# Forgetting attention: the keys' gate sums move from the exponential's bias into the score product

**Trace summary.** One profiled execution on the slowest core, in us unless ns is written; L12 is line 12 of the kernel. 1 busy time (PEld: TensorE's weight loads), 2 busy tenths in 40 slices (PEclk: granted clock), 3 DMA queues, 4 the chain that ended last, 5 costly groups with the idle time before them and its releaser, 6 DMA issues.

```text
span 3992.3 us, 60073 instructions; the slowest of 8 cores (3965.4 to 3992.3 us)
## 1 busy us (share of the span) xinstructions
PE 3521.8 (88%) x19128; PEld 1667.9 (42%) x19128; DVE 1466.2 (37%) x2505; ACT 1827.9 (46%) x3192; POOL 839.5 (21%) x1084
## 2 busy tenths in 40 slices
PE   3898999988788989999949989999969888899996
PEld 1553444433344434444425534444424444344442
DVE  4663531422433335123136636214233332441312
ACT  2666431321589873212126764313217889532220
POOL 1463221213100013112125623112130000121211
PEclk9897999998899999999979979999979999999998
DMA  6343054543100013456464421545421002054654
GB/s 183 71 83 60 14 77 66 72 81 57 14 14 12 15 22 53 67 100 126 66 156 81 89 45 27 72 69 75 65 37 17 14 12 33 1 75 66 109 79 87
DMA packets 138413, 245.83 MB, mean 62 GB/s; under 512 B 19328, under 2 KB 21376, under 8 KB 138112
## 3 DMA queue, kind: packets, MB, share of 16 engines
q0 software_dynamic: 94176, 171.48, 29.6%
q1 hardware_dynamic: 43936, 70.50, 6.1%
HBM read 368.17 MB, written 19.92 MB: 97 GB/s over the span
## 4 chain that ended last, share of the span: by engine, by line
PE 74%; ACT 6%; issue 6%; DVE 6%; DMA 5%; POOL 2%; SPq 1%; ACTq 0%; DVEq 0%; POOLq 0%
PE pb L1093 22%; PE pb L1083 21%; PE pb L859 9%; PE pb L1070 5%; PE pb L1033 4%; PE pb L1046 3%; ACT scrB L1235 2%; DMA mixT_s<-scrF 2%; PE pb L1023 2%; PE pb L886 2%; PE pb L942 1%; DVE hT_s L1397 1%; DVE scrF L1409 1%; ACT rl_s L1192 1%; DMA wr_s<-wall 1%
## 5 line engine op out<-in xcount | busy, mean ns | idle before, releaser
L1083 PE MATMUL pb<-hT_s,wr_s 128*128 128x512 bf16 x4096 | 910.2, 386 | 10.1 <-ACT scrB L1346 5.2
L1615 POOL DMA_DIRECT2D wr_s<-wall x575 | 308.1, 536 | 2115.5 <-PE pb L1093 819.9
L1083 PEld LDWEIGHTS pb<-hT_s,wr_s 128*128 128x128 bf16 x4096 | 405.2, 99 | 512.7 <-issue 64.1
L1346 ACT ACTIVATE scrB<-pb 128x512 bf16<-128x512 f32 x512 | 304.7, 597 | 590.7 <-PE pb L1083 576.8
L1235 ACT ACTIVATE scrB<-pb,small_s 128x512 bf16<-128x512 f32 x960 | 526.9, 632 | 51.3 <-PE pb L1049 22.2
L1093 PE MATMUL pb<-mixT_s,wr_s 128*128 128x512 bf16 x2048 | 475.5, 387 | 0.0
L1093 PE MATMUL pb<-u2hi_s,wr_s 128*128 128x512 bf16 x2048 | 455.0, 379 | 1.4 <-DMA wr_s<-wall 1.3
L1070 PE MATMUL pb<-scrB,u2hi_s 128*128 128x512 bf16 x960 | 330.9, 347 | 79.3 <-ACT scrB L1235 66.0
L1352 ACT ACTIVATE scrB<-pb 128x512 bf16<-128x512 f32 x128 | 76.4, 597 | 700.1 <-DVE hT_s L1600 700.1
L1600 DVE CAST hT_s<-pb 128x512 bf16<-128x512 f32 x128 | 82.5, 686 | 840.3 <-PE pb L1093 840.3
L1093 PEld LDWEIGHTS pb<-mixT_s,wr_s 128*128 128x128 bf16 x2048 | 203.8, 100 | 251.7 <-issue 21.4
(11 more groups left out here) (179 smaller groups left out, 4140.8 us busy)
## 6 DMA issues: line engine op xcount, KB each, us to landing
wr_s<-wall POOLq DMA_DIRECT2D x575, 256.0 KB, 4.0
mixT_s<-scrF SPq DMA_DIRECT2D x192, 128.0 KB, 2.4
outT<-scrF SPq DMA_DIRECT2D x64, 256.0 KB, 3.2
u2hi_s<-wall POOLq DMA_DIRECT2D x63, 256.0 KB, 5.9
xT_s<-xT SPq DMA_DIRECT2D x4, 2048.0 KB, 23.6
xT_s<-xT SPq DMA_DIRECT2D x32, 256.0 KB, 5.8
mixT_s<-wall POOLq DMA_DIRECT2D x16, 256.0 KB, 8.5
u2hi_s<-rtab SPq DMA_DIRECT2D x32, 128.0 KB, 4.2
```

The lines of the kernel that those rows point to most:

```text
L1083: ins = pe.matmul(pb[:], lhsT=wu[:, k, :], rhs=hT[:, k, bsl(b)], start=k == 0, stop=k == 7)
L1346: act.activation(out=r[:], in_=at("up", *k)[:], func=AF.Relu).then_inc(*M.at("relu", tuple(k)))
L1615: pool.dma_start(out=buf[slot], in_=wall_d[wall_idx[unit]]).then_inc(*M.at(f"w_{slot}", n, 16))
```

**Old kernel.**

| what | us |
|---|---|
| time, median of 3 | 3986.78 |
| time of the profiled execution | 3993.81 |
| span of its slowest core (core 3) | 3992.3 |
| TensorE busy over the span | 3521.8 (88%) |
| ScalarE busy | 1827.9 (46%) |
| VectorE busy | 1466.2 (37%) |
| GpSimd busy | 839.5 (21%) |
| entry of the attention, 960 to 1010: TensorE busy; granted clock | 22.39; 0.69 |
| the same, 1010 to 1060 | 38.87; 0.80 |
| attention stream, 1180 to 1240: TensorE, ScalarE busy; granted clock | 53.18, 54.19; 1.00 |
| longest wait of TensorE at the entry (a norm's sum, L886) | 14.9 |
| the two gate sums on TensorE (L1002, L1004), on the chain of waits | 0.33 + 0.33 |

**Task.**

```python
log_f = jax.nn.log_sigmoid(f_logit + b_forget)            # (B, S, H), 12 heads of 64
c = jnp.cumsum(log_f, axis=1).transpose(0, 2, 1)          # (B, H, S)
...
s = jnp.einsum('bhqd,bhkd->bhqk', qb, kh).astype(jnp.float32) * scale     # scale = 64 ** -0.5
s = s + cb[..., None] - c[:, :, None, :]                  # + c of the query, - c of the key
s = jnp.where(causal, s, -jnp.inf)
p = jax.nn.softmax(s, axis=-1)
out = jnp.einsum('bhqk,bhkd->bhqd', p, vh)
```

**Modification.** The key's gate sum is no longer a column for the exponential. For each block of 512 keys ScalarE writes the sum as a bf16 row (drow), as before for the queries; VectorE computes what that rounding lost (krest), rounds it to a second row (kmid), and the rest of that to a third (klow). With a row of ones they lie 32 partitions apart in one table, and small transfers carry four rows of it to rows 64 to 67 of the keys. The queries have -1 in rows 64 to 66 and their own gate sum in row 67. The product now goes over 68 rows instead of 128, so the key buffers are not cleared; the two sums by key column and the chain that carried them are gone, and two of the query projections stand between the row sums.

```diff
--- before.py
+++ after.py
@@ -529,16 +529,14 @@
         forget(3)
         block("k", 2)
         block("k", 3)
-        P.take(AB, ("tb", s), ("carry", (s, NT - 2)))
-        P.take(AB, ("db", s), ("dcol", s))
         P.add("fsum", s)
         block("v", 2)
         block("v", 3)
         for g in range(NBLK):
-            P.take(P4, ("rb", s, g), ("drow", (s, g)))
+            P.take(P4, ("rb", s, g), ("drow", (s, g)), ("krow", (s, g, 0)))
             P.add("frow", s, g)
-        block("q", 0)
-        block("q", 1)
+            if g < 2:
+                block("q", g)
         n = len(tiles)
         for kind, *k in stream:
             if kind == "fill":
@@ -790,12 +788,11 @@
         sinT = u2hi[:, 12288:16384].bitcast(F32)
         qf0 = small[:, 1024:1152]
         kf0 = small[:, 1152:1280]
-        nlogf = small[:, 128:320].rearrange("p (t h) -> p t h", h=12)
-        carry = small[:, 320:512].rearrange("p (t h) -> p t h", h=12)
-        dcol = small[:, 512:704].rearrange("p (t h) -> p t h", h=12)
-        sprev = small[:, 704:896].rearrange("p (t h) -> p t h", h=12)
-        nl_flat, ca_flat, dc_flat = small[:, 128:320], small[:, 320:512], small[:, 512:704]
-        drow = tab[0:12, 0:2048]
+        nlogf = small[:, 0:192].rearrange("p (t h) -> p t h", h=12)
+        sprev = small[:, 192:384].rearrange("p (t h) -> p t h", h=12)
+        nl_flat = small[:, 0:192]
+        drow, kmid, klow, kone = (tab[32 * i:32 * i + 12, :] for i in range(4))
+        krest = small[32:44, 512:1024]
         FT = fox_stream()[1]
         MSTEPS = mem_steps()
 
@@ -996,15 +993,9 @@
                 if b == 3:
                     ins.then_inc(*M.at("fl", s))
 
-            def fsum(s):
-                tb = spot("tb", s)
-                w.wait_ge("nlogf", (s, "ln"))
-                pe.matmul(tb[:, 0:192], lhsT=ones_f, rhs=nl_flat, start=True, stop=True).then_inc(*M.at("tb", s))
-                db = spot("db", s)
-                pe.matmul(db[:, 0:192], lhsT=U_f, rhs=nl_flat, start=True, stop=True).then_inc(*M.at("db", s))
-
             def frow(s, g):
                 rb = spot("rb", s, g)
+                w.wait_ge("nlogf", (s, "ln"))
                 for i in range(4):
                     n = 4 * g + i
                     ins = pe.matmul(rb[0:12, tsl(i)], lhsT=nlogf[:, n, :], rhs=U_f, start=True, stop=n == 0)
@@ -1042,8 +1033,12 @@
                         w.wait_ge("feq", (s, p, qb, 1))
                         w.wait_ge("fek", (s, p, kt // 4, 1))
                         w.wait_ge("dq_" + P.spot[("qx", s, p, qb)], (s, p, qb))
+                        if p == 0:
+                            w.wait_ge(f"dk0_{kt // 4}", s)
+                        else:
+                            w.wait_ge("dk_" + P.spot[("kx", s, p)], (s, p))
                         sc = spot("fs", s, i)
-                        ins = pe.matmul(sc[:, 0:wd], lhsT=at("kx", s, p)[:, hh, tsl(kt)], rhs=qx(("qx", s, p, qb))[:, hh, BLK - wd:BLK],
+                        ins = pe.matmul(sc[:, 0:wd], lhsT=at("kx", s, p)[0:68, hh, tsl(kt)], rhs=qx(("qx", s, p, qb))[0:68, hh, BLK - wd:BLK],
                                         start=True, stop=kt < 4 * qb)
                         if kt >= 4 * qb:
                             ins = pe.matmul(sc[:, 0:128], lhsT=ident_bf, rhs=neg_bf, start=False, stop=True)
@@ -1131,8 +1126,6 @@
                     rss(*k)
                 elif kind == "fl":
                     fl(*k)
-                elif kind == "fsum":
-                    fsum(*k)
                 elif kind == "frow":
                     frow(*k)
                 elif kind == "fill":
@@ -1228,11 +1221,9 @@
                 if i < len(FT):
                     m, p, qb, hh, kt = FT[i]
                     wd = fox_width(FT[i])
-                    w.wait_ge("dcol", s)
                     w.wait_ge("fs", (s, i))
                     pt = spot("fp", s, i)
-                    bias = dcol[:, kt, 2 * p + hh:2 * p + hh + 1] if m == "f" else 0.0
-                    act.activation(out=pt[:, 0:wd], in_=at("fs", s, i)[:, 0:wd], func=AF.Exp, bias=bias, scale=0.125).then_inc(
+                    act.activation(out=pt[:, 0:wd], in_=at("fs", s, i)[:, 0:wd], func=AF.Exp, scale=0.125).then_inc(
                         *M.at("fex", (s, i)))
                 if i >= AHEAD and fox_last(FT[i - AHEAD]):
                     m, p, qb, hh, kt = FT[i - AHEAD]
@@ -1480,16 +1471,17 @@
                                                        op0=ALU.mult, op1=ALU.add)
                     ins.then_inc(*M.at("state", (s, h, n)))
 
-            def fsum(s):
-                dve.memset(carry[:, 0, :], 0.0).then_inc(*M.at("carry", (s, -1)))
-                w.wait_ge("tb", s)
-                for n in range(NT - 1):
-                    w.wait_ge("carry", (s, n - 1))
-                    dve.tensor_tensor(out=carry[:, n + 1, :], in0=carry[:, n, :], in1=at("tb", s)[:, n * 12:(n + 1) * 12],
-                                      op=ALU.add).then_inc(*M.at("carry", (s, n)))
-                w.wait_ge("carry", (s, NT - 2))
-                w.wait_ge("db", s)
-                dve.tensor_tensor(out=dc_flat, in0=at("db", s)[:, 0:192], in1=ca_flat, op=ALU.add).then_inc(*M.at("dcol", s))
+            def key_rows(s, g):
+
+                w.wait_ge("drow", (s, g))
+                dve.scalar_tensor_tensor(out=krest, in0=at("rb", s, g)[0:12, :], scalar=-8.0, in1=drow[:, bsl(g)],
+                                         op0=ALU.mult, op1=ALU.subtract).then_inc(*M.at("krow", (s, g, 0)))
+                w.wait_ge("krow", (s, g, 0))
+                dve.tensor_copy(out=kmid[:, bsl(g)], in_=krest).then_inc(*M.at("krow", (s, g, 1)))
+                w.wait_ge("krow", (s, g, 1))
+                dve.tensor_tensor(out=klow[:, bsl(g)], in0=krest, in1=kmid[:, bsl(g)], op=ALU.subtract).then_inc(
+                    *M.at("krow", (s, g, 2)))
+                w.wait_ge("krow", (s, g, 2))
 
             for kind, *k in P.order:
                 if kind == "cin":
@@ -1553,8 +1545,8 @@
                     bfb = cst[:, C_BF:C_BF + 12].rearrange("p (o h) -> p o h", o=1).broadcast_to([128, NT, 12])
                     dve.tensor_tensor(out=nlogf, in0=at("fl", s)[:, 0:192].rearrange("p (t h) -> p t h", h=12), in1=bfb,
                                       op=ALU.add).then_inc(*M.at("fadd", s))
-                elif kind == "fsum":
-                    fsum(*k)
+                elif kind == "frow":
+                    key_rows(*k)
                 elif kind == "fill":
                     s, t, p, b, part = k
                     if part == 1 and t == "v":
@@ -1665,15 +1657,13 @@
                     for i in range(2):
                         pool.memset(buf[f"VX{i}"][:, :, 64:128], 1.0).then_inc(*M.at("fset", (s, "v", f"VX{i}")))
                     w.wait_ge("fset", (s, "v", "VX1"))
-                    for i in range(2):
-                        pool.memset(buf[f"KX{i}"][64:128, :, :], 0.0).then_inc(*M.at("fset", (s, "k0", i)))
-                        w.wait_ge("fset", (s, "k0", i))
-                        pool.memset(buf[f"KX{i}"][64:65, :, :], 1.0).then_inc(*M.at("fset", (s, "k1", i)))
-                        w.wait_ge("fset", (s, "k1", i))
+                    if s == 0:
+                        pool.memset(kone, 1.0).then_inc(*M.at("kone", 0))
+                        w.wait_ge("kone", 0)
                 elif kind == "fqz":
                     z = pspot("fqz", *k)
                     w.wait_ge("xt_pool", (k[0], 0, 3, 3, 7))
-                    pool.memset(z[64:128, :], 0.0).then_inc(*M.at("fqz", tuple(k)))
+                    pool.memset(z[:].bitcast(BF)[64:96, :], -1.0).then_inc(*M.at("fqz", tuple(k)))
                     w.wait_ge("fqz", tuple(k))
                 elif kind == "fsum":
                     s, = k
@@ -1742,6 +1732,22 @@
                     for p0 in (0, 64):
                         ins = sp.dma_start(out=sw[p0:p0 + 64, :], in_=raw[64 - p0:128 - p0, :])
                         ins.then_inc(*M.at(full, (s, t, h, b), 16))
+                elif kind == "frow":
+                    s, g = k
+                    w.wait_ge("kone", 0)
+                    w.wait_ge("drow", (s, g))
+                    w.wait_ge("krow", (s, g, 2))
+                    for hh in range(2):
+                        sp.dma_start(out=at("kx", s, 0)[64:68, hh, bsl(g)], in_=tab[hh:hh + 97:32, bsl(g)]).then_inc(
+                            *M.at(f"dk0_{g}", s, 16))
+                elif kind == "fill" and k[1] == "k" and k[2] > 0 and k[3] == 0 and k[4] == 1:
+                    s, t, p, b, part = k
+                    for name, key in P.before[("kx", s, p)]:
+                        w.wait_ge(name, key)
+                    r = 2 * p
+                    for hh in range(2):
+                        sp.dma_start(out=at("kx", s, p)[64:68, hh, :], in_=tab[r + hh:r + hh + 97:32, :]).then_inc(
+                            *M.at("dk_" + P.spot[("kx", s, p)], (s, p), 16))
```

(2 more changed lines are left out.)

**Predicted.** In the attention stream TensorE was taken to be as busy as ScalarE, its waits bounding the gain. Entries 26, streams 48 and removed sums 1 made 75 us off 3986.8: 3912 us, range 3878 to 3950.

**Effect.** New time over old: 0.9846, so faster.

The changed kernel takes 3923.91 us (median of 4), the kernel before 3986.55 us: a ratio of 0.9846, 95% interval 0.9822 to 0.987, or about 61 us less. One execution of each kernel, at 4338.53 and 4214.09 us, fell in a slower state, over 5% above the others, and is left out of the ratio. The profiled executions took 3993.81 us before and 3919.31 us after.

What follows compares the result with a forecast made beforehand.

Steps and rivals of the forecast that it cites:

- within 2%: Whole kernel: the time stays within 2% of the kernel before, chance 0.52; faster by over 2% had 0.45.
- Four memsets of 3.52 us: Attention entry: GpSimd's clearing puts 14.1 us per sequence on the path; one 1.8 us memset remains, about 26 us gained.
- the dropped gate sums: On the chain: the two removed sums, 0.33 us each, give 1 us in both sequences.
- 14.9 us idle piece of TensorE: Attention entry: TensorE's one idle piece was tied to the four memsets, so nearly all of it should come back.
- The exponential loses 97 ns with its bias: Attention stream: 694 ns with bias, 597 without, for 512 columns; over 445 gated exponentials 43 us of ScalarE per sequence.
- two thirds of TensorE's listed waits: Attention stream: of waits of 28.0 and 9.3 us behind ScalarE, 24 us per sequence come back, 48 in both.
- What is added: Three VectorE operations on 12 rows per block and small transfers lie aside, covered by query projections between the row sums.
- The way to the other side: Scores wait for transfers; 68 rows at half rate add 255 us over 672 tiles, about 4170 us; slower by over 2%: 0.03.

**Why the prediction was right.**

The forecast was 3912 us, in a range of 3878 to 3950, with "within 2%" the likelier side; the measured 3923.9 us lie in that range, 1.5% below the kernel before. The main cause of the gain is the bias operand: each gated exponential of the attention read a column of SBUF as its bias, and without it 512 columns take 604 ns instead of 694. That alone is about 39 us of the 61. Dropping the operand in the kernel before, with its gate sums, memsets and 128 rows in place, shortened the two attention streams by 20.0 and 20.3 us, to 378.2 and 377.3 us; giving the changed kernel a column of zeros as bias lengthened them by 22 us each, and the kernel took 3967.45 us. The second cause is GpSimd's clearing of the key buffers ahead of the residual adds, about 22 us: put back alone it made the two entries of the attention (last product of the MLP to first score) 13.3 and 10.9 us longer, and the kernel took 3948.5 us. With both put back it stood at 1.0014 of the kernel before (1.0003 to 1.0026).

Point by point:

- *Four memsets of 3.52 us are on the path at each entry, 26 us come back in all.* Right in mechanism, a little large. The entries gave 22.5 us, the dropped gate sums, 0.33 us each, among them. During the memsets VectorE worked ahead on its three tiles for a while, and then waited 11.82 us: about that wait, not the memsets' 14.1 us, was the gain. The 14.9 us idle piece of TensorE that the prediction tied to the memsets was another one, of the next block's norm, and is still 14.8 us; the memsets' piece was 12.1 us and is now 2.0. That the misread piece was nearly as long as the memsets is chance.
- *The exponential loses 97 ns with its bias, about 43 us of ScalarE per stream.* Right: 90 ns, and 41 us less busy time.
- *Of that, two thirds of TensorE's listed waits of 37.3 us, 24 us per stream, come back.* This is the term that was mis-sized: it was 19 to 20 us. No row stood behind the two thirds (which are 24.9 us), so that they came this near is partly luck. The listed waits were also no bound, as the step took them to be. A wait's first 0.16 us behind a 512-column product count as busy, so 353 us of "busy" TensorE before held waiting that the list did not: counted from start to start of its products, TensorE lost 77 us in the first stream before and 55 us after. Leaving out one exponential at the end of each head and query block took 35.4 us off each stream, although the list held only 32.4 us over it. The Trainium skill, page "Perfetto Trace Analysis", section "Identifying the Most-Contended Engine", says that matmul busy time is not a good measure of how close TensorE is to its limit; the same products read 353, 346 and 337 us busy here, as their waits shrank.
- *Why only half of ScalarE's 41 us came back.* TensorE waits mostly at the ends of the heads (of each head and block of 512 queries), where a logarithm and an exponential of the sums delay the tiles by 1.3 us: of its 55 us lost in the changed kernel, 48 fall within 3 us after such a logarithm starts. Elsewhere its products run nearly back to back, and a shorter exponential gives little: 74 us less by computing half of each wide exponential shortened a stream by 24 us, a third, and 22 of these came at the ends. 40 us less at the ends alone gave 35 us, in which the earlier multiplication of the output has a part that was not measured by itself.
- *What is added (VectorE's operations on 12 rows, small transfers) lies aside.* Nearly right. TensorE waits once per entry, 0.4 us, for the new VectorE operations. With both savings put back the rest of the change cost about 6 us: the memset of ones, 1.8 us behind the four others, and 2.7 us in each stream. By an estimate 1.5 us of the 2.7 are the 480 score products, each of which lets the next one start 3 ns later than before; the cause of the rest stays open.
- *The way to the other side: scores over 68 rows at half the rate, 0.38 us more each.* It did not come: from a 512-column score product to the next start it is 0.219 us, against 0.216 over 128 rows.

**What to carry to other kernels.**

Look at what a short instruction reads beside its tile: a per-partition bias cost 80 to 90 ns in every exponential here, at 128 columns as at 512, and a few rows in a product that runs anyway replaced it at 3 ns a product. To size what a faster engine gives, find where its partner really waits, and measure that from start to start of the instructions, since TensorE's busy time holds the first part of each wait. A memset in an in-order queue costs what the next engine waits behind it, which can be less than its own length if that engine had work ahead.

**What the runs showed of the hardware.**

- A memset on GpSimd of 1 row x 4096 bf16 took 3504 ns, one of 64 rows 3506 ns, one of 12 rows x 2048 1799 ns: the columns set the time, not the rows. Setting row 64 to one cost as much as clearing 64 rows.
- A zero column as bias is as dear as any other: 694 ns for 512 columns against 604 without, 372 against 292 for 128.
- A score product over 68 rows let the next product start 3 ns later than one over 128 rows, at 128 columns (59 against 56 ns) as at 512 (219 against 216 ns).
